# A hybrid GDN, MLA and mLSTM step on one core: filler pieces of a GDN head move, and TensorE no longer waits for itself at output tiles

## What was changed

Eight pieces leave the place ahead of q sum (24 become 16). Seven of them are issued behind the last piece that follows kk and qk, ahead of level 1; the eighth is left to `ahead.finish()`. Every piece behind it is one place earlier in the tile than the piece that stood there. ACT's take of the second tile moves from ahead of "k turned" to behind the decays. In the output stage PE increments split_used behind both tiles of a turn and doesn't wait for it; ACT waits for split_used itself, and one nop a turn stays, without a label.

```diff
@@ -660,7 +660,7 @@
                     B = s_gdn.body("pe", pe, l * H_A + h)
 
                     ahead = Ahead(B, int(l * STREAM_HALVES + h * 8 + (STREAM["gates"] + 8)), 4)
-                    ahead.cells(24)
+                    ahead.cells(16)
                     B.wait("act", "q squared")
                     B.did(column_sums(wa, wt(9)), "q sum")
                     ahead.cells(4)
@@ -683,6 +683,7 @@
                             B.wait("dve", "qk decayed0")
                         B.did(each_tile(wb, wt(1), wt(0)), f"qk{d}")
                         ahead.cells(2 + d)
+                    ahead.cells(7)
 
                     for v in range(1, LEVELS):
                         for d in range(2):
@@ -906,10 +907,11 @@
                 for f in range(0, KT // 2):
                     B = s_out.body("pe", pe, l * (KT // 2) + f)
                     n0_ = int(l * STREAM_HALVES + f * 4 + (STREAM_HALVES - STREAM["out"]))
-                    used_and(B, project(pj[0], n0_, rest_split), n0_ + 2, "first")
+                    project(pj[0], n0_, rest_split).then_inc(split_used, 1)
 
                     B.wait("dve", "begun")
-                    used_and(B, project(pj[1], n0_ + 2, rest_split), n0_ + 2 + 2, "second")
+                    project(pj[1], n0_ + 2, rest_split).then_inc(split_used, 1)
+                    B.did(pe.nop())
 
                     B.wait("dve", "taken0")
                     B.leave()
@@ -1075,7 +1077,6 @@
                     for tile, kind in ((row_g[1], 0), (row_beta[1], 1)):
                         act.dma_start(tile, rows[kind, bass.ds(h + 4, 1), :].partition_broadcast(P)).then_inc(rows_in[1], 16)
                     sigmoid(B, xt(9), xt(7), "z sigmoid")
-                    take(B, n0_, 1, xt(5))
                     B.wait("pe", "k turned")
                     B.did(A(wt(2), wa[:, 0:TOK], ACT.Copy))
                     B.wait("pe", "v turned")
@@ -1086,6 +1087,8 @@
                         B.did(A(colt[:, 6 * d + 5, :], colt[:, 6 * d + 4, :], ACT.Exp), f"kdec col{d}")
                         B.wait("dve", f"gap{d}")
                         B.did(A(DECAY[d], DECAY[d], ACT.Exp), f"decay{d}")
+                    take(B, n0_, 1, xt(5))
+
                     def by_columns(out, src, column, label):
 
                         for t in range(TILES):
@@ -1277,8 +1280,9 @@
                     act.dma_start(x_tile(k), came[:, k, :]).then_inc(x_ahead, 16)
                 for f in range(0, KT // 2):
                     B = s_out.body("act", act, l * (KT // 2) + f)
-                    for j, name in enumerate(("first", "second")):
-                        B.wait("pe", name)
+                    n0_ = int(l * STREAM_HALVES + f * 4 + (STREAM_HALVES - STREAM["out"]))
+                    for j in range(2):
+                        act.wait_ge(split_used, n0_ + 2 * j + 4)
                         B.did(A(halves(wt(j)), pj[j][:, :, 0:HALF], ACT.Square), f"square{j}")
                     B.end()
```

## The computation

```python
def _gdn_chunked(q, k, v, g, beta, s0):      # of one head, in chunks
    decay = exp(where(incl, g[..., :, None] - g[..., None, :], -inf))
    kb = k * beta[..., None]
    a = where(strict, einsum('bhncd,bhnsd->bhncs', kb, k) * decay, 0.0)
    t = triangular_solve(a + eye, eye, left_side=True, lower=True, unit_diagonal=True)
    u = einsum('bhncs,bhnsv->bhncv', t, vb)
    w = einsum('bhncs,bhnsk->bhnck', t, kb * exp(g)[..., None])
    qk = einsum('bhncd,bhnsd->bhncs', q, k) * decay
    ...                                      # then a scan over the chunks

# in a layer
y = jnp.concatenate([out_a, out_b, out_c], axis=-1) @ p['w_out']
x = x + gate * _rmsnorm(y, p['g_post'])
```

## Baseline

| | us |
|---|---|
| median of 3 runs (lowest, highest) | 3518.26 (3517.22, 3524.12) |
| the profiled execution | 3517.89 |
| its span, first to last instruction | 3516.0 |
| PE, POOL, DVE, ACT busy | 3249.6, 2057.3, 1282.2, 875.5 |
| mean granted share of PE's clock | 0.976 |

### One profiled run, no edit

The page is one execution under the profiler, slowest core; times in us unless marked ns, Lnnn a source line. Parts: engine busy times, 40 slices in busy tenths (PEclk is TensorE's granted clock), DMA queues, the critical chain, the costliest instruction groups (busy, mean ns, idle before and its releaser), DMA issues. The chain is left out here.

```text
span 3516.0 us, 55807 instructions
## 1 busy us (share of the span) xinstructions
PE 3249.6 (92%) x22962; PEld 2937.9 (84%) x22962; DVE 1282.2 (36%) x2402; ACT 875.5 (25%) x1766; POOL 2057.3 (59%) x2475
## 2 busy tenths in 40 slices
PE   6899999999999989899987999999999998998996
PEld 2488788889999987779986898888999998777996
DVE  1336555442222113332126456556332211333112
ACT  1423333331111222221015233333112122222000
POOL 3283433536666884246877734533788887333786
PEclk9999999999999999999999999999999999999998
DMA  8432432414444220012222322321223321100322
GB/s 320 172 115 82 128 98 83 142 41 130 131 132 126 69 74 31 31 37 99 73 96 76 116 63 65 103 71 55 77 80 85 84 74 64 37 30 32 111 73 105
DMA packets 121423, 317.24 MB, mean 90 GB/s; under 512 B 18192, under 2 KB 27536, under 8 KB 120016
## 3 DMA queue, kind: packets, MB, share of 16 engines
q1 hardware_dynamic: 90432, 261.27, 23.7%
q10 hardware_dynamic: 30736, 52.40, 4.4%
HBM read 300.53 MB, written 13.08 MB: 89 GB/s over the span
## 5 line engine op out<-in xcount | busy, mean ns | idle before, releaser
L435 POOL TENSOR_SCALAR w_hi<-raw 128x256 fp32r<-128x256 f32 x1216 | 1047.2, 887 | 1397.3 <-PE projection L535 778.1
L440 POOL TENSOR_TENSOR w_lo<-raw,w_hi 128x256 fp32r<-128x256 f32 x1216 | 960.0, 820 | 0.0
L533 PE MATMUL projection<-h_hi,w_hi 128*128 128x320 f32 x2304 | 760.5, 330 | 8.0 <-ACTq L1180 3.9
L535 PE MATMUL projection<-h_hi,w_lo 128*128 128x320 f32 x2304 | 715.4, 310 | 0.0
L534 PE MATMUL projection<-h_lo,w_hi 128*128 128x320 f32 x2304 | 714.5, 310 | 0.0
L480 PE MATMUL projection<-h_hi,w_hi 128*128 128x320 f32 x1984 | 619.2, 312 | 32.6 <-POOLq L445 17.6
L481 PE MATMUL projection<-h_lo,w_hi 128*128 128x320 f32 x1984 | 613.6, 309 | 0.0
L482 PE MATMUL projection<-h_hi,w_lo 128*128 128x320 f32 x1984 | 613.6, 309 | 0.0
L533 PEld LDWEIGHTS projection<-h_hi,w_hi 128*128 128x128 f32 x2304 | 436.8, 190 | 50.6 <-issue 47.5
L534 PEld LDWEIGHTS projection<-h_lo,w_hi 128*128 128x128 f32 x2304 | 437.3, 190 | 0.0
L535 PEld LDWEIGHTS projection<-h_hi,w_lo 128*128 128x128 f32 x2304 | 435.2, 189 | 0.0
(11 more groups left out here) (356 smaller groups left out, 4629.7 us busy)
## 6 DMA issues: line engine op xcount, KB each, us to landing
raw<-in_w_stream SPq DMA_DIRECT2D x304, 512.0 KB, 3.7
fill<-in_w_fill SPq DMA_DIRECT2D x256, 256.0 KB, 2.7
work<-in_w_ada SPq DMA_DIRECT2D x64, 512.0 KB, 4.9
work<-rows ACTq DMA_DIRECT2D x32, 320.0 KB, 4.0
xo<-rows ACTq DMA_DIRECT2D x32, 320.0 KB, 4.6
xo<-in_x ACTq DMA_DIRECT2D x1, 5120.0 KB, 16.6
work<-in_x ACTq DMA_DIRECT2D x16, 320.0 KB, 4.9
x_kept<-xo ACTq DMA_DIRECT2D x4, 1280.0 KB, 4.5
```

The source lines that it names most:

```text
L435: nc.gpsimd.tensor_scalar(w_hi[:, s, cs, :], raw[:, s, cs, :], 1.0, None, ALU.mult).then_inc(split_part, 1)
L440: nc.gpsimd.tensor_tensor(w_lo[:, s, cs, :], raw[:, s, cs, :], w_hi[:, s, cs, :].bitcast(F32), ALU.subtract).then_inc(split_part, 1)
L533: mm(o, w_hi[:, half, c, :], h_hi[:, k, hs], start=(k == 0), stop=False)
L535: last = mm(o, w_lo[:, half, c, :], h_hi[:, k, hs], start=False, stop=(k == KT - 1))
```

## Expected

PE bounds the kernel, busy 92% of the span, so only its waits move. From 3517.89 us: 52.8 (level 1) - 7.5 (new waits) + 16.3 (output tiles) = 61.6 less, 3456 us; own range 3449 to 3462, wider 3446 to 3470.

## Timing with the edit

Change in run time: -1.7%.

The kernel runs in 3463.74 us, median of four runs (3456.81 to 3464.09); four runs of the kernel before gave a median of 3521.19. The measured ratio is 0.9831, 95% interval 0.981 to 0.9851: 59.5 us less by this ratio, 57.5 by the medians, where the prediction said 61.6 (a ratio of 0.9825) and 3456. The profiled execution took 3456.81 us, the lowest of the four and 7 us under the other three, with a span of 3454.7; a second series gave 3460.68, 62.9 under its own runs of the kernel before. From profile to profile the spans differ by 61.3 us.

The account below looks back on a forecast made before the run.

Parts of the forecast that it names:

- Level 1: PE's wait for DVE ahead of inverse level 1 in eight GDN heads goes: 52.8 us less (36.3 idle, 16.5 clock).
- Output tiles: PE's wait for its own last matmul at 30 output-stage tile boundaries goes, 0.54 us each: 16.3 us less.
- rival C: Output boundary cost belongs to the change of tile and stays, so that edit does nothing: 3472 us; chance 0.07.
- The new waits: At q sum and k sum PE now waits: 7.5 us lost, 7.3 of it in three layer-1 heads.
- B: Clock falls at both new waits of layer 1's three tight heads, 2.1 us each, six are 12: 3468; chance 0.12.
- E: Five fewer clock falls at o sum as the heads shift, 2.1 us each: 3446 us; chance 0.07.
- D: Wait at level 1 only moves to q sum and k sum; only output tiles gain: 3502 us; chance 0.06.
- F: Ahead of level 1, POOL splits the ninth of ten pieces' weights too late, 74 us in eight heads: 3530; chance 0.03.
- The moved takes, the fill and POOL: ACT's later takes, fill loads and POOL's splits beside DVE: 0 each; at worst 4, 5 and 6.7 us.

Follow-up runs that it names:

- second series: The changed kernel measured again, unedited, beside its own nine runs of the kernel before: 3460.68 us, ratio 0.982.
- extra-matmul run: Kernel before with 18 extra matmuls of constants, whose results nothing reads, ahead of level 1 in every head: 3504.92 us, ratio 0.9949.
- with 12 pieces: Changed kernel with 12 pieces ahead of q sum instead of 16 and 11 ahead of level 1 instead of 7: 3541.11 us, ratio 1.0051.

## Review

### Why the prediction was right

The sum is right, and so are the places where it is won and lost, though the median of 3463.74 lies 1.7 us above the forecast's own range of 3449 to 3462 (the kernel before measured 2.9 higher beside it, too, than in the prediction's table).

**Level 1, right to 0.4 us in sum, not in its split.** 53.2 us went where 52.8 were predicted, wait and clock together. But the prediction's 16.5 of clock is what was left after the idle time. The extra-matmul run, at full clock with the transpose as late as before, gives back 11.1 of it at level 1; of the other 5.4, 2.9 is the wait for DVE's second transpose that the slow clock had hidden.

**Output tiles, right: 16.3 of 16.3.** The reason was right too. With the self-wait put back alone 13.1 came back; rival C, that the change of tile itself costs it, is out.

**The new waits, right in place and near in sum, with two errors that cancel by luck.** Level 1's 53.2 less the heads' 46.3 leaves 6.9 where 7.5 were predicted. The prediction had 1.4 us at q sum (1.8 with the wait for POOL) and 1.0 at k sum, no loss by the clock. The trace has 3.4 at q sum, then a fall, and no wait at k sum:

```profile
2045.91 1.10 PE L561 MATMUL wa<-work,constants 128*128 128x512 f32 x2 [1.83 <-ACT work L1126]
...
2067.20 1.82 PE L561 MATMUL wa<-work,constants 128*128 128x512 f32 x2 [3.41 <-ACT work L1064]
...
2074.08 1.02 PE L561 MATMUL wb<-work,constants 128*128 128x512 f32 x2
```

The first row is o sum. Before, it stood behind the same wait and the clock fell:

```profile
2088.39 1.65 PE L561 MATMUL wa<-work,constants 128*128 128x512 f32 x2 [1.83 <-ACT work L1123]
```

Without that fall the 16 pieces end 17.88 us after o sum (19.47 before), and without the 0.38 for POOL. But "q squared" hangs on DVE and ACT, so q sum starts 21.3 us after o sum in the one kernel and could have started 21.2 after it in the other. The 1.6 us that PE won became wait: 1.4 + 0.4 + 1.6 = 3.4. The windows of 4 us from o sum and from q sum show the clock, full behind the one and low behind the other:

```profile
2045.91:2049.91 4.00, 4.00 (x26) 3.33 (x30) 1.04 (x1) 1.54 (x2) 4.00 (x6) 1.00 0.13 51
...
2067.20:2071.20 4.00, 4.00 (x13) 3.02 (x14) 3.90 (x5) 2.11 (x5) 4.00 (x6) 0.57 0.07 29
```

q sum to k sum took 6.88 instead of the predicted 5.16 + 1.0: the fall ate the wait at k sum, as the prediction said it would, and 0.7 more. A tight head gained 3.9 us; its level 1 gave 7.06 and 2.4 were to be taken off, 4.7. That is some 0.7 short in each of three. Layer 0 made it good: its heads gained 27.3 us, where level 1 gave 25.1. One part of that is a fall at the third o sum of layer 0 that no longer comes, 1.6 us in the fourth head; the rest stays open.

**Rivals.** B was half there: one fall in each tight head, not two, and it cost 0.7 net of the wait that it ate. A fall's own price was 1.7 us there (6.88 - 5.16), 1.6 at o sum (19.47 - 17.88) and 1.4 at level 1 (11.1 / 8), not the 2.1 of B and E, which took all of the 16.5 for clock. E was half there too: four of the six falls at o sum are gone, but three of them lie in the tight heads, where the chain through ACT took the gain as wait; the fourth paid. D is out: the o sums come earlier by what level 1 gave, less the new waits. F is out: PE waits for POOL ahead of pieces 0.8 us in all, less than the 1.9 before; its sort of end was reached only in another way, with 12 pieces.

**The moved takes, the fill and POOL**: costed at nothing, and no row of PE waiting for ACT's copies in the levels has come up. DVE's 112 mask products take 2.6 us longer in all, where the prediction counted 6.7 at worst, and no wait of PE shows it. The fill waits grew from 0.6 to 1.9 us, and to 3.5 in the second series.

### What to carry to other kernels

Before filler is moved away from a wait, find what the other engines do with its results: a queue that takes a tile between two links of a chain makes the piece that fills the tile a part of the chain. Work moved to where PE waits longest pays twice, in idle time (36.3 us here) and in clock (11.1), but read how the chain behind the wait ends: a PE that gets there sooner only waits longer. And a matmul's own increment can release the consumer; an engine that waits for its own last instruction to pass that on pays for it at every tile, 0.54 us here.

### What the hardware showed beyond the prediction

A PE wait for its own last matmul cost 0.33 us from start to start, though the profile counts no idle time for it, and 0.54 with a nop and an increment behind it.

The same wait of 1.83 us at o sum was followed by 1.2 GHz in three heads of the kernel before and by full clock in the same three of the changed one, with the same matmuls behind it. In both kernels the first three heads of layer 0 wait 2.09 us there; three falls before, two after, one in the second series. By the Trainium skill, "TensorE: Matmul & The Clock Gate", section "A second HAM failure mode: psum-queue depth-cycling", frequent small idle spells between groups of matmuls make the clock swing and cost time at each re-warm. The trace agrees where a fall came (o sum's first matmuls 1.65 instead of 1.10), but not that each such wait brings one. What decides it in a given head no run here settles. The longer waits, 3.3 to 7.7 us, at q sum, at k sum and at the old level 1, each came with a fall in the traces of the kernel before, of the changed one and of the one with 12 pieces.
